# Expert blocks of 112 token slots instead of 128 in a two-layer decoder trunk

**Profile.** The page is one execution under the profiler, slowest core; times in us unless marked ns, Lnnn a source line. Parts: engine busy times, 40 slices in busy tenths (PEclk is TensorE's granted clock), DMA queues, the critical chain, the costliest instruction groups (busy, mean ns, idle before and its releaser), DMA issues.

```text
span 1664.9 us, 21152 instructions
## 1 busy us (share of the span) xinstructions
PE 1581.3 (95%) x7128; PEld 1256.5 (75%) x7128; DVE 1259.1 (76%) x1544; ACT 1060.5 (64%) x1258; POOL 18.7 (1%) x47
## 2 busy tenths in 40 slices
PE   5997999999899779999999999999999999999995
PEld 4776788887777657787787787787777777777783
DVE  5665654544566579889988988998998988988994
ACT  3553444444346347777777777777777777776773
POOL 0010000000001000000000000000000000000000
PEclk9997999999899779999999999999999999999998
DMA  9431555555333139999999998998998998998990
GB/s 324 137 126 64 187 180 179 189 188 177 110 130 103 63 121 331 369 327 332 361 332 331 361 351 310 360 365 298 359 364 299 366 356 299 364 363 304 352 356 27
DMA packets 197578, 437.68 MB, mean 263 GB/s; under 512 B 10132, under 2 KB 26516, under 8 KB 197396
## 3 DMA queue, kind: packets, MB, share of 16 engines
q1 hardware_dynamic: 196516, 433.31, 74.0%
q0 software_dynamic: 1008, 3.67, 0.6%
HBM read 435.91 MB, written 1.05 MB: 262 GB/s over the span
## 4 chain that ended last, share of the span: by engine, by line
PE 85%; DVE 7%; issue 4%; ACT 3%; DMA 1%; DVEq 0%; ACTq 0%; SPq 0%
PE bank L1060 26%; PE bank L1062 25%; PE bank L1061 25%; DVE w_lo L328 2%; PE bank L1293 2%; PE bank L1222 2%; ACT w_hi L323 2%; DVE x_res L992 1%; DVE hid L769 1%; PE bank L1303 1%; PE bank L1157 1%; PE bank L1144 1%; PE bank L1143 1%; DMA const<-in_const 1%; PE bank L1046 1%
## 5 line engine op out<-in xcount | busy, mean ns | idle before, releaser
L328 DVE TENSOR_TENSOR w_lo<-raw,w_hi 128x1024 fp32r<-128x1024 f32 x820 | 989.9, 1223 | 247.5 <-ACT w_hi L323 238.8
L323 ACT CAST w_hi<-raw 128x1024 fp32r<-128x1024 f32 x820 | 854.4, 1050 | 407.4 <-PE bank L1062 403.4
L1060 PE MATMUL bank<-w_hi,hT_hi 128*128 128x512 f32 x1376 | 565.8, 411 | 8.8 <-DVE hT_lo L693 2.6
L1062 PE MATMUL bank<-w_hi,hT_lo 128*128 128x512 f32 x1376 | 547.5, 398 | 0.0
L1061 PE MATMUL bank<-w_lo,hT_hi 128*128 128x512 f32 x1376 | 546.8, 397 | 0.0
L1060 PEld LDWEIGHTS bank<-w_hi,hT_hi 128*128 128x128 f32 x1376 | 261.1, 190 | 87.4 <-issue 15.2
L1062 PEld LDWEIGHTS bank<-w_hi,hT_lo 128*128 128x128 f32 x1376 | 260.7, 189 | 63.5
L1061 PEld LDWEIGHTS bank<-w_lo,hT_hi 128*128 128x128 f32 x1376 | 261.4, 190 | 58.2 <-issue 1.9
L1060 PE MATMUL bank<-w_hi,hidT_hi 128*128 128x512 f32 x560 | 222.9, 398 | 4.2 <-DVE hidT_lo L897 4.2
L1062 PE MATMUL bank<-w_hi,hidT_lo 128*128 128x512 f32 x560 | 221.9, 396 | 0.0
L1061 PE MATMUL bank<-w_lo,hidT_hi 128*128 128x512 f32 x560 | 221.5, 396 | 0.0
(11 more groups left out here) (172 smaller groups left out, 760.1 us busy)
## 6 DMA issues: line engine op xcount, KB each, us to landing
raw<-in_l_we SPq DMA_DIRECT2D x336, 1024.0 KB, 5.1
raw<-in_l_w SPq DMA_DIRECT2D x42, 1024.0 KB, 5.1
raw<-in_l_w_in SPq DMA_DIRECT2D x32, 512.0 KB, 6.9
raw<-in_l_w_in SPq DMA_DIRECT2D x8, 1024.0 KB, 5.5
raw<-in_l_w_out SPq DMA_DIRECT2D x8, 1024.0 KB, 5.0
const<-in_const SPq DMA_DIRECT2D x1, 1168.5 KB, 8.9
x_res<-in_x SPq DMA_DIRECT2D x1, 1024.0 KB, 4.9
gain<-in_l_norm_mix POOLq DMA_DIRECT2D x2, 512.0 KB, 6.7
```

The costliest lines, as they stand in the source:

```text
L323: act.copy(w_hi[:, m % CUT_SLOTS, :], raw_half(m)).then_inc(hi_done, 1)
L328: dve.tensor_tensor(w_lo[:, m % CUT_SLOTS, :], raw_half(m), w_hi[:, m % CUT_SLOTS, :].bitcast(F32), ALU.subtract).then_inc(cut_done, 1)
L1060: pe.matmul(out, a_hi, hi, start=first, stop=False)
L1062: return pe.matmul(out, a_lo, hi, start=False, stop=last)
```

**Timings so far.**

| what | value |
|---|---|
| time, median of 3 runs | 1666.53 us |
| the runs | 1660.32, 1666.53, 1666.9 us |
| span of the profiled execution (its time is not listed apart from these runs) | 1664.9 us |
| TensorE matmul busy | 1581.3 us, 95% |
| VectorE busy | 1259.1 us, 76% |
| ScalarE busy | 1060.5 us, 64% |
| HBM traffic | 262 GB/s over the span |

**Computes.**

```python
def moe_swiglu(h, w_router, we1, we3, we2):
    logits = x @ w_router
    top_val, top_idx = lax.top_k(logits, 2)          # two experts for each token
    gates = softmax(top_val)
    ...                                              # for every expert e, its tokens tok and gates g:
        xb = x_pad[tok]
        hid = silu(xb @ we1[e]) * (xb @ we3[e])
        y = y.at[tok].add((hid @ we2[e]) * g[:, None])
```

**Change tried.** A block holds 112 slots (`CAP`). All that the kernel does with a block follows: matmuls of the expert stage take 112 stationary columns, gathered and transposed blocks are 112 columns apart, element-wise work covers 112 partitions or columns. The dense layer stays at 128. Up to three passes are in the program, the second behind a test for a count above 112, the third behind one for a count above 224.

```diff
-CAP = P
+CAP = 112
+PASSES = -(-S // CAP)
...
-            with sp.If(most > CAP):
-                experts(1)
-                sp.nop()
+            for pass_no in range(1, PASSES):
+                with sp.If(most > CAP * pass_no):
+                    experts(pass_no)
+                    sp.nop()
...
-                    act.copy(hidT_hi[:, t, :], bank[2 + t][:, :]).then_inc(hidT_hi_done, 1)
+                    cols = CH * (P if tokens == TT else CAP)
+                    act.copy(hidT_hi[:, t, 0:cols], bank[2 + t][:, 0:cols]).then_inc(hidT_hi_done, 1)
...
-                        ins = product(banks[t][:, :], a_hi[:, kk, t * P:(t + 1) * P],
-                                      a_lo[:, kk, t * P:(t + 1) * P], m, slice(k * WIDE, (k + 1) * WIDE),
+                        ins = product(banks[t][0:width, :], a_hi[:, kk, t * P:t * P + width],
+                                      a_lo[:, kk, t * P:t * P + width], m, slice(k * WIDE, (k + 1) * WIDE),
                                       kk == 0, kk == KD - 1)
...
+                width = P if tokens == TT else CAP
...
-                            ins = pe.transpose(bank[2 + t][:, c * P:(c + 1) * P], hid[:, t, c * P:(c + 1) * P], ident)
+                            ins = pe.transpose(bank[2 + t][:, c * width:(c + 1) * width],
+                                               hid[0:width, t, c * P:(c + 1) * P], ident[0:width, 0:width])
...
-                                    ins = product(y_banks[2 * t + out][:, :], hidT_hi[:, t, cc * P:(cc + 1) * P],
-                                                  hidT_lo[:, t, cc * P:(cc + 1) * P], m,
+                                    ins = product(y_banks[2 * t + out][0:width, :],
+                                                  hidT_hi[:, t, cc * width:(cc + 1) * width],
+                                                  hidT_lo[:, t, cc * width:(cc + 1) * width], m,
...
-                    pe.matmul(bank[SCATTER_BANKS[item]][:, :], spread[:, t * P:(t + 1) * P],
-                              y_sb[:, half * 512:(half + 1) * 512], start=True, stop=True).then_inc(scatter_done, 1)
+                    pe.matmul(bank[SCATTER_BANKS[item]][:, :], spread[0:CAP, t * P:(t + 1) * P],
+                              y_sb[0:CAP, half * 512:(half + 1) * 512], start=True, stop=True).then_inc(scatter_done, 1)
...
-                        ins = pe.transpose(bank[1][:, t * P:(t + 1) * P], gated[:, t, :], ident)
+                        ins = pe.transpose(bank[1][0:CAP, t * P:(t + 1) * P], gated[:, t, :], ident)
```

More of the change, by code:

```diff
@@ L269, in hybrid_trunk @@
         act_chain = sem("act_chain")
-        dve_chain, dve_chain_pass, dve_chain_end = sem("dve_chain"), sem("dve_chain_pass"), sem("dve_chain_end")
+        dve_chain, dve_chain_end = sem("dve_chain"), sem("dve_chain_end")
+        dve_chain_pass = [sem(f"dve_chain_pass{i}") for i in range(1, PASSES)]
         def linker(eng, s):
@@ L555, in silu @@
                     scale = rstd_x[:, t:t + 1] if tokens == TT else 1.0
-                    act.activation(hid[:, t, :], bank[t][:, :], ACT.Silu, scale=scale).then_inc(silu_done, 1)
+                    rows = P if tokens == TT else CAP
+                    act.activation(hid[0:rows, t, :], bank[t][0:rows, :], ACT.Silu, scale=scale).then_inc(silu_done, 1)
             def hid_hi(count, trip, tokens):
@@ L592, in gathered_hi @@
                     act.wait_ge(gather_done, per_trip(trip, 2) + half + 1)
-                    act.copy(hg_hi[:, half * 4:half * 4 + 4, :], bank[4 + half][:, :].rearrange("p (k c) -> p k c", k=4)
+                    act.copy(hg_hi[:, half * 4:half * 4 + 4, :],
+                             bank[4 + half][:, 0:4 * CAP].rearrange("p (k c) -> p k c", k=4)
                              ).then_inc(hg_hi_done, 1)
@@ L610, in expert @@
                 for half in range(2):
-                    act.copy(y_sb[:, half * 512:(half + 1) * 512], bank[6 + half][:, :]).then_inc(y_copied, 1)
+                    act.copy(y_sb[0:CAP, half * 512:(half + 1) * 512], bank[6 + half][0:CAP, :]).then_inc(y_copied, 1)
                 if not last:
@@ L626, in _ @@
             most = act.value_load(counts[0:1, NE:NE + 1], min_val=0, max_val=S)
-            with act.If(most > CAP):
-                experts(1)
-                act.nop()
+            for pass_no in range(1, PASSES):
+                with act.If(most > CAP * pass_no):
+                    experts(pass_no)
+                    act.nop()
             root(6, rstd_x)
@@ L890, in hidden @@
                     else:
-                        dve.tensor_tensor(hid[:, t, :], hid[:, t, :], bank[2 + t][:, :], ALU.mult).then_inc(hid_done, 1)
+                        dve.tensor_tensor(hid[0:CAP, t, :], hid[0:CAP, t, :], bank[2 + t][0:CAP, :], ALU.mult
+                                          ).then_inc(hid_done, 1)
             def hid_lo(count, trip, tokens):
@@ L896, in hid_lo @@
                     dve.wait_ge(hidT_hi_done, count + t + 1 + per_trip(trip, NG))
-                    dve.tensor_tensor(hidT_lo[:, t, :], bank[2 + t][:, :], hidT_hi[:, t, :].bitcast(F32), ALU.subtract
-                                      ).then_inc(hidT_done, 1)
+                    cols = CH * (P if tokens == TT else CAP)
+                    dve.tensor_tensor(hidT_lo[:, t, 0:cols], bank[2 + t][:, 0:cols], hidT_hi[:, t, 0:cols].bitcast(F32),
+                                      ALU.subtract).then_inc(hidT_done, 1)
             dve.wait_ge(x_in, 16)
@@ L981, in gathered_lo @@
                         dve.tensor_tensor(hg_lo[:, half * 4:half * 4 + 4, :],
-                                          bank[4 + half][:, :].rearrange("p (k c) -> p k c", k=4),
+                                          bank[4 + half][:, 0:4 * CAP].rearrange("p (k c) -> p k c", k=4),
                                           hg_hi[:, half * 4:half * 4 + 4, :].bitcast(F32), ALU.subtract
@@ L1014, in expert @@
                             dve.wait_ge(spread_done, trip + 1)
-                            dve.tensor_copy(spread, bank[1][:, 0:S]).then_inc(spread_ready, 1)
+                            dve.tensor_copy(spread[0:CAP, :], bank[1][0:CAP, 0:S]).then_inc(spread_ready, 1)
                         if not (last and m >= 2 * PER_FFN):
@@ L1029, in _ @@
             most = dve.value_load(counts[0:1, NE:NE + 1], min_val=0, max_val=S)
[L1030 to L1033, removed]
+            for pass_no in range(1, PASSES):
+                with dve.If(most > CAP * pass_no):
+                    experts(pass_no, linker(dve, dve_chain_pass[pass_no - 1]))
+                    dve.wait_ge(scatter_added, 4 * (pass_no + 1) * (NE + 1))
+                    dve.nop()
             final_norm(linker(dve, dve_chain_end))
@@ L1062, in product, with half_product @@
                 return pe.matmul(out, a_lo, hi, start=False, stop=last)
-            def half_product(m, kk0, a_hi, a_lo, banks, trip=0):
+            def half_product(m, kk0, a_hi, a_lo, banks, trip=0, width=P):
                 await_cut(m, trip)
@@ L1069, in half_product, with d_product @@
                         kk = kk0 + k
-                        ins = product(banks[t][:, :], a_hi[:, kk, t * P:(t + 1) * P],
-                                      a_lo[:, kk, t * P:(t + 1) * P], m, slice(k * WIDE, (k + 1) * WIDE),
+                        ins = product(banks[t][0:width, :], a_hi[:, kk, t * P:t * P + width],
+                                      a_lo[:, kk, t * P:t * P + width], m, slice(k * WIDE, (k + 1) * WIDE),
                                       kk == 0, kk == KD - 1)
                 ins.then_inc(half_used, 1)
-            def d_product(n, half, a_hi, a_lo, banks, trip=0, stage=None):
+            def d_product(n, half, a_hi, a_lo, banks, trip=0, stage=None, width=P):
                 for u, m in enumerate(halves(n)):
@@ L1080, in d_product @@
                         pe.wait_ge(hT_done, 4 * stage + 2 * half + u + 1)
-                    half_product(m, half * KT + u * (KT // 2), a_hi, a_lo, banks, trip)
+                    half_product(m, half * KT + u * (KT // 2), a_hi, a_lo, banks, trip, width)
             def mixer(layer):
@@ L1246, in swiglu @@
                         d_product(n, half, a_hi, a_lo, [bank[b0 + t] for t in range(tokens)], trip,
-                                  stage=(2 if tokens == TT and j < 2 else None))
+                                  stage=(2 if tokens == TT and j < 2 else None), width=width)
                     if kind == "w1" and half == 0 and g:
@@ L1341, in _ @@
             most = pe.value_load(counts[0:1, NE:NE + 1], min_val=0, max_val=S)
-            with pe.If(most > CAP):
-                experts(1)
-                pe.nop()
+            for pass_no in range(1, PASSES):
+                with pe.If(most > CAP * pass_no):
+                    experts(pass_no)
+                    pe.nop()
 NAMES = ["x"] + [f"l{l}_{n}" for l in range(2) for n in ("norm_mix", "w_in", "b_f", "mix_gain", "w_out", "norm_ffn")] + [
```

**Forecast.** TensorE was taken to bound the expert stage, busy for all of a 120 us window. From 1666.5 us, 6.9 us saved and 3.1 us added gave 1662.7 us; predicted was 1662 us, between 1636 and 1670 us.

**Outcome.** About level: a run takes 0.41% less time than it did.

The changed kernel takes 1657.77 us (median of 13 runs, 1653.58 to 1659.6) against 1664.18 us for the kernel before in the same runs: a ratio of 0.9959, 95% interval 0.9951 to 0.9968, or 6.4 us less. The span of its profiled execution is 1657.2 us. The second pass did not run: the experts' weights were read 336 tiles long, as before.

What follows compares the result with a forecast made beforehand.

Steps and rivals of the forecast that it cites:

- narrower gathers and transposes: Expert stage, TensorE: one column in eight less to stream saves at most 0.86 us an expert, 6.9 us over eight.
- a second branch: End of the kernel: one more jump over an unused pass adds 3.07 us of issue with nothing waited for.
- the distance between products: Expert matmuls: streaming 512 weight columns rules, so the 233 ns spacing stays with 112 stationary columns; nothing saved.
- The rival: Expert products: spacing follows all columns loaded and streamed, 227.5 ns at 624; 23.5 us saved, 1639 us; no separate chance.
- The gather's share: Gather in the expert stage, 32 instructions in 3.74 us: streaming fewer columns saves at most 0.47 us an expert.
- second rival: Gather and transposes: held by their own 128-column loads, they save nothing and the time is 1670 us; no separate chance.
- The transposes' share: Hidden transposes in the expert stage: seven groups an expert save 0.055 us each, 0.39 us an expert.
- The strongest way to slower: Expert stage: an expert draws over 112 choices, the second pass runs, near 2,700 us; slower by over 0.5% had 0.10.

**Why the time was forecast and the reasons were not.**

The forecast was 1662 us, within 1636 to 1670, and 1657.77 us was measured. The sum behind it was 6.9 us saved by narrower gathers and transposes less 3.1 us for a second branch, taken from 1666.5 us, the median of three runs of the kernel before; over thirteen runs that is 1664.18 us. The measured 6.4 us are made of other terms: over eight experts the traces show 7.9 us from products standing closer and 2.1 us from transposes, nothing from gathers, and 4.3 us given back at the branch, 5.7 us together. That the forecast came so near in time was luck: it counted 3.8 us for gathers that did not come, 1.0 us too much for transposes and 1.2 us too little for the branch, and the 7.9 us that it put at nothing outweighed them.

**The main cause is the one the forecast set aside: the distance between products.** It said that streaming 512 weight columns rules a product, so the 233 ns would stay when the stationary block shrinks from 128 to 112 columns. They fell to 230.9 ns in the mean. With the products alone put back to 128 loaded columns the kernel took 1664.95 us, a ratio of 1.0001 to the kernel before: 7.2 us, the whole net gain, hang on those 16 columns. In the dense layer, never narrowed, the distance is 233.3 to 233.4 ns in all eight profiles. So the step that failed is the forecast that a narrower stationary block leaves the distance at 233 ns.

**The rival had the right place and the wrong law.** It let the distance follow all 640 loaded and streamed columns and gave 227.5 ns and 1639 us. At 112 columns some stretches do run at 227 ns, but most do not, and the distance does not follow the loaded columns: 233.2 ns at 128, 228.7 at 124, 230.9 at 112, 231.0 at 96, 231.1 at 64. At 64 columns the kernel took 1657.09 us, no better than at 112. Shown is that a full 128 is slower than everything below it that was tried; why, and why 124 is the best of them, is open, and so is whether the columns loaded or the rows of the result written, which narrow together, make the difference. Each of these means is of one profiled execution, and with the third pass left out of the program the products at 112 columns were 230.5 ns apart, so 230.9, 231.0 and 231.1 are not to be told apart. They are made differently, though: at 124 and 112 columns stretches at 227 ns stand beside slower ones (52 and 21% of the averages over six successive distances are 228 ns or less), while at 96 and 64 no such stretch exists and nearly all averages lie from 229.5 to 232.5 ns.

**Most of the distance is the stream, but not at a column a cycle.** The forecast set 213 ns for 512 columns at 2.4 GHz against the measured 233. With half the stream and 64 loaded columns, products at full clock were 117.6 ns apart rather than 106.7; at half clock 213 ns, a column a cycle. The Trainium skill, "TensorE: Matmul & The Clock Gate", section "Back-to-back issue gap", gives N / 2.4 + 2.5 ns for an isolated matmul, 216 ns for 512 columns; the traces show 227 to 234 ns for these float32r products, which stand in a row, and the measurement decides.

**The gather's share was wrong.** 0.47 us an expert had been counted for streaming 112 instead of 128 columns. Its 32 instructions took 3.74 us before and after, and stayed 111.7 ns apart at 96 too. What did not change is the 128-column block that it loads; that this load holds it is argued from there and was not isolated, though weight loads were under way for 18.3 of the gather's 18.7 us in five experts. The forecast had named this as its second rival, for the gather and the transposes together.

**The transposes' share was right in kind.** 0.39 us an expert were forecast; within the groups of four the distances fell from 108.8 to 96.3 ns, 0.26 us an expert, 2.1 us in all. They load 128 columns as well, yet follow the width of the block: 83.0 ns at 96 slots. The columns that they stream and the rows that they load shrink together here.

**The branch was sized too low.** 3.1 us were counted; the stretch from the last add to the final norm grew from 4.07 to 8.40 us, 4.3 us. With the third pass left out of the program it was 3.97 us again and the kernel took 1652.57 us. In three more programs that hold the third pass (products at 128, 124 and 64 loaded columns) it was 8.67, 8.76 and 8.03 us, so the long stretch is no chance of one execution. The Trainium skill, "Runtime: NRT & Kernel Launch", section "Instruction fetch mechanics", says that a taken branch to code outside the fetched pages waits for a DMA of that code; the trace fits this, with seven instruction packets in that stretch against two without the third pass, but does not show which of them the engine waited for.

**The strongest way to slower was closer than the mean of 64 made it look.** Blocks of 96 slots ran the second pass and took 2676.82 us, near the 2,700 us forecast for such a case. The largest count lies between 97 and 112, so 112 slots pass by 15 at most, for these inputs.

**What to carry to other kernels.**

Where matmuls with a full block of 128 stationary columns set the pace, trying a few columns fewer costs little; but measure several widths, because here the gain was neither proportional nor even in one direction (1652.64 us at 124 loaded columns, 1657.77 at 112, 1657.09 at 64, 1664.95 at 128). What a narrower operand pays has to be looked up instruction by instruction: the gather, which streams it, did not move at all, the transposes did, and the products, which only load it, brought most. Code behind a branch that is never taken still costs at the jump, here 4.3 us for a third pass, against 6.4 us that the change gained in all; and a block cut close to the largest count risks a second pass worth about 1,000 us.

**What the runs showed of the hardware.**

- One column a cycle would make 213 ns for products of 512 streamed float32r columns at 2.4 GHz, but no stretch of them was that close: 227 ns at best, 233 ns at 128 loaded columns. With 256 columns they were 117.6 ns apart at the full clock and 213 ns at half of it.
- At 112 and 124 loaded columns a stretch of products can hold 227 ns for dozens of products, beside others at 230 to 234 ns; at 64 and 96 columns nearly all stay near 231 ns, at 128 near 233 ns.
- Shorter weight loads did show in the load's own records, 188 ns at 128 columns, 174 at 112, 134 at 64, about 0.84 ns a column; the same page of the Trainium skill, "TensorE: Matmul & The Clock Gate", section "LDWEIGHTS (loading the stationary operand)", has columns / 1.2, 0.83 ns a column. The trace agrees with that slope, not with the length: 128 columns would take 107 ns by it, where the record shows 188. From 112 to 64 columns none of it reached the distance between products.
